# One pool of eight PSUM banks for every matmul output, and other durations in the order's model

**Profiler page.** The page is one execution under the profiler, slowest core; times in us unless marked ns, Lnnn a source line. Parts: engine busy times, 40 slices in busy tenths (PEclk is TensorE's granted clock), DMA queues, the critical chain, the costliest instruction groups (busy, mean ns, idle before and its releaser), DMA issues.

```text
span 2735.2 us, 39101 instructions; the slowest of 8 cores (2694.2 to 2735.2 us)
## 1 busy us (share of the span) xinstructions
PE 2480.7 (91%) x13666; PEld 1246.3 (46%) x13666; DVE 1738.0 (64%) x3043; ACT 1582.4 (58%) x2351; POOL 208.8 (8%) x567
## 2 busy tenths in 40 slices
PE   6888899978899989999999989999899998998797
PEld 4443345533445444454445444454444544454343
DVE  3765775738656486574865577664875658654654
ACT  4764774627746377472866377653785448742452
POOL 2101111101210011000100000000010000000010
PEclk9999999989999999999999999999999999999898
DMA  9969577896897857865445544545345453435343
GB/s 174 190 150 172 110 138 128 178 199 164 177 185 183 227 138 194 190 176 200 130 134 157 170 139 140 154 151 177 123 141 152 137 203 113 137 105 178 106 150 120
DMA packets 119709, 430.19 MB, mean 157 GB/s; under 512 B 13280, under 2 KB 13408, under 8 KB 119520
## 3 DMA queue, kind: packets, MB, share of 16 engines
q1 hardware_dynamic: 90000, 324.13, 35.7%
q0 software_dynamic: 29520, 103.56, 24.1%
HBM read 471.94 MB, written 59.24 MB: 194 GB/s over the span
## 4 chain that ended last, share of the span: by engine, by line
PE 68%; DMA 16%; ACT 10%; DVE 3%; issue 2%; POOL 0%; SPq 0%; ACTq 0%; POOLq 0%; DVEq 0%
PE pg L572 60%; DMA sb_wsl<-w_in 4%; PE pg L610 3%; DMA sb_xbf<-xT 2%; DMA sb_wsl<-scr_win 2%; PE pg L773 2%; DMA sb_wsl<-w_up 2%; DMA sb_wsl<-w_o 1%; ACT sb_resid L926 1%; ACT sb_xbf L846 1%; PE pg L901 1%; DMA scr_wug<-sb_wsl 1%; DMA sb_wsl<-w_b 1%; DVE sb_resid L725 1%; PE pd L663 1%
## 5 line engine op out<-in xcount | busy, mean ns | idle before, releaser
L572 PE MATMUL pg<-sb_xbf,sb_wsl 128*128 128x512 bf16 x6400 | 1486.7, 388 | 153.4 <-DMA sb_wsl<-w_in 35.5
L572 PEld LDWEIGHTS pg<-sb_xbf,sb_wsl 128*128 128x128 bf16 x6400 | 623.1, 99 | 918.3 <-issue 250.6
L572 PE MATMUL pg<-sb_arena,sb_wsl 128*128 128x512 bf16 x1408 | 311.8, 379 | 0.5 <-DMA sb_wsl<-w_dn 0.4
L823 DVE SCALAR_TENSOR_TENSOR sb_t32a<-sb_t32a,pg 128x512 f32<-128x512 f32 x96 | 66.0, 687 | 259.5 <-PE pg L572 259.5
L572 PEld LDWEIGHTS pg<-sb_arena,sb_wsl 128*128 128x128 bf16 x1408 | 136.8, 98 | 162.4 <-issue 2.5
L880 DVE SCALAR_TENSOR_TENSOR sb_t32b<-sb_gs,sb_cst,sb_t32b 128x512 f32<-128x512 f32 x176 | 131.9, 750 | 118.9 <-ACT sb_t32b L878 118.4
L817 ACT ACTIVATE sb_t32a<-pg 128x512 f32<-128x512 f32 x96 | 57.1, 597 | 239.9 <-PE pg L572 237.0
L874 ACT ACTIVATE sb_gs<-pg 128x512 f32<-128x512 f32 x176 | 104.2, 592 | 145.3 <-PE pg L572 139.6
L891 DVE TENSOR_TENSOR sb_arena<-pg,sb_t32b 128x512 bf16<-128x512 f32 x176 | 121.2, 689 | 76.6 <-PE pg L572 76.0
L875 POOL COPY sb_cy<-sb_gs 128x2 f32<-128x2 f32 x176 | 51.6, 293 | 1345.8 <-ACT sb_gs L874 1345.6
L675 DVE SCALAR_TENSOR_TENSOR sb_sh<-sb_sh,sb_el,pd 128x128 f32<-128x128 f32 x384 | 132.0, 344 | 29.0 <-PE pd L663 25.0
(11 more groups left out here) (149 smaller groups left out, 3371.3 us busy)
## 6 DMA issues: line engine op xcount, KB each, us to landing
sb_wsl<-scr_win SPq DMA_DIRECT2D x196, 512.0 KB, 4.3
sb_wsl<-scr_wug SPq DMA_DIRECT2D x66, 512.0 KB, 4.1
sb_wsl<-w_in POOLq DMA_DIRECT2D x60, 512.0 KB, 10.1
sb_wsl<-w_up POOLq DMA_DIRECT2D x55, 512.0 KB, 7.0
sb_wsl<-scr_wuv SPq DMA_DIRECT2D x55, 512.0 KB, 3.6
sb_wsl<-scr_wdn SPq DMA_DIRECT2D x40, 512.0 KB, 3.7
scr_win<-sb_wsl SPq DMA_DIRECT2D x32, 512.0 KB, 8.9
sb_resid<-xT SPq DMA_DIRECT2D x32, 512.0 KB, 7.7
```

The source lines that it names most:

```text
L572: last = e.matmul(out, lhsT=slot[:, k * 256 + j * 128:k * 256 + (j + 1) * 128], rhs=rhs3[:, k0 + k, :], start=(k0 + k == 0), stop=(k0 + k ...
L823: fw.dve([TH, v], [TH], lambda e, v=v, th=th: e.scalar_tensor_tensor(out=th, in0=th, scalar=1.0, in1=v.ap[:], op0=ALU.add, op1=ALU.mult), ...
```

**Timings so far.**

- time, median of 3: 2726.98 us (2726.39 to 2727.12)
- profiled execution: time: 2736.76 us
- profiled execution: span of the slowest core, core 6: 2735.2 us
- spans of the eight cores: 2694.2 to 2735.2 us
- granted TensorE clock, core 6: 0.968

**Task.**

```python
D_MODEL = 1024; BATCH = 8; SEQ = 4096; D_FF = 2816   # chunks of 64, 8 heads of 128
h = x @ w_in                                   # (B,T,8192)
u, v, q, f_pre, i_in, og, g_a, g_b = jnp.split(h, splits, axis=-1)
y_a = sgu_mixer(gelu(u), gelu(v), ...)         # u * (W_s LN(v) + b), 128-position blocks
y_b = hgrn2_mixer(q, f_pre, i_in, og, ...)     # S_t = diag(f_t) S_{t-1} + (1-f_t) i_t^T; o_t = S_t^T q_t
merged = sigmoid(g_a) * (y_a @ w_branch[0]) + sigmoid(g_b) * (y_b @ w_branch[1])
x = layer_norm(ALPHA * x + merged @ w_out, ...)
ffn = (gelu(causal_dwconv3(x @ w_gate)) * (x @ w_val)) @ w_down
ple = sigmoid(x @ ple_w_gate) * (p @ ple_w_proj)
x = layer_norm(ALPHA * x + ffn + ple, ...)
```

**Change tried.** All eight banks now form the one pool `GEN`, and the state products, outputs and transposes draw from it too; a transpose writes the first half of an f32 bank seen as bf16. The costs that the simulated order uses are altered: each ScalarE operation by +0.085 us, each VectorE operation by +0.03 us, a few sizes, the issue of a DMA from 0.07 to 0.36 us (SyncE) and from 1.0 to 1.1 us (GpSimd), and the modelled DMA rate from 320 to 330 or 300 KB per us. `PERIOD` goes from 310 to 300. What each instruction computes stays as it was.

```diff
--- before.py
+++ after.py
@@ -23,7 +23,7 @@
 NSLOT_H = 2
 NSLOT_R = 3
 NSLOT_B = 3
-PERIOD = 310.0
+PERIOD = 300.0
 H_KEY = (-85.0, -25.0, 15.0, 80.0)
 H_SPAN = 40.0
 B_KEY, B_SPAN = 0.0, 170.0
@@ -83,6 +83,10 @@
 class Op:
     __slots__ = ("eng", "ins", "outs", "fn", "cost", "key", "tset", "dsem", "nbytes", "n", "succ", "indeg",
                  "rt", "alloc", "uses", "pre", "gate", "st", "end")
+
+
+def q_cast(op):
+    return op.eng == "pool"
 
 
 class FW:
@@ -214,16 +218,16 @@
         return self._record("pe", ins, outs, fn, n * (cols / 2400.0 + 0.0025))
 
     def act(self, ins, outs, fn, n=512, ptrs=0, tset=None):
-        return self._record("act", ins, outs, fn, 0.13 + n / 1200.0 + 0.093 * ptrs, tset)
+        return self._record("act", ins, outs, fn, 0.215 + n / 1200.0 + 0.093 * ptrs, tset)
 
     def dve(self, ins, outs, fn, n=512, cost=None):
-        return self._record("dve", ins, outs, fn, cost if cost is not None else 0.16 + n / 960.0)
+        return self._record("dve", ins, outs, fn, (cost if cost is not None else 0.16 + n / 960.0) + 0.03)
 
     def pool(self, ins, outs, fn, cost):
         return self._record("pool", ins, outs, fn, cost)
 
     def dma(self, q, dsem, ins, outs, fn, nbytes, after=()):
-        return self._record(q, ins, outs, fn, 0.07 if q == "sp" else 1.0, None,
+        return self._record(q, ins, outs, fn, 0.36 if q == "sp" else 1.1, None,
                             dsem if callable(dsem) else (lambda d=dsem: d), nbytes, after)
 
     def hold(self):
@@ -313,7 +317,7 @@
             free[e] = st + cost
             if op.dsem is not None:
                 b = max(dma_free, st + 1.0)
-                dma_free = b + op.nbytes / 320000.0
+                dma_free = b + op.nbytes / (300000.0 if q_cast(op) else 330000.0)
                 end = dma_free + 1.2
             else:
                 end = st + cost + (0.17 if e == "pe" else 0.06)
@@ -474,10 +478,7 @@
         def ps(name, shape, dt):
             return es.enter_context(nc.psum_tensor(name, shape, dt))
 
-        GEN = Pool("pg", [ps(f"pg{i}", [128, TT], F32) for i in range(4)], True)
-        DP = Pool("pd", [ps(f"pd{i}", [128, TT], F32) for i in range(2)], True)
-        OP_ = Pool("po", [ps("po0", [128, TT], F32)], True)
-        TP = Pool("pt", [ps("pt0", [128, 1024], BF16)], True)
+        GEN = Pool("pg", [ps(f"pg{i}", [128, TT], F32) for i in range(8)], True)
 
         s_cst = sem("d_cst")
         s_bs = sem("d_bs")
@@ -638,13 +639,13 @@
                     fw.act([TA], [KT], lambda e, tA=tA, kt=kt: e.activation(out=kt, in_=tA, func=AF.Copy))
                     fw.dve([Q2, TB, LB], [Q2], lambda e, q2=q2, tB=tB, h=h: e.scalar_tensor_tensor(
                         out=q2, in0=q2, scalar=qsc[:, h:h + 1], in1=tB, op0=ALU.mult, op1=ALU.mult), n=560)
-                    pt = VT(TP)
+                    pt = VT(GEN)
                     fw.pe([KH, CONSTB], [pt], lambda e, kh=kh, pt=pt: [e.transpose(
-                        out=pt.ap[:, b * 128:(b + 1) * 128], in_=kh[:, b * 128:(b + 1) * 128], identity=ident[:]) for b in range(4)][-1], 128, 4)
+                        out=pt.ap[:].bitcast(BF16)[:, b * 128:(b + 1) * 128], in_=kh[:, b * 128:(b + 1) * 128], identity=ident[:]) for b in range(4)][-1], 128, 4)
                     fw.act([pt], [KAB], lambda e, ka=ka, pt=pt: e.activation(
-                        out=ka[0:64], in_=pt.ap[0:64, 0:512].rearrange("p (b c) -> p b c", c=128), func=AF.Copy))
+                        out=ka[0:64], in_=pt.ap[0:64, :].bitcast(BF16)[:, 0:512].rearrange("p (b c) -> p b c", c=128), func=AF.Copy))
                     fw.dve([pt, KAB], [KAB], lambda e, kb=kb, pt=pt: e.tensor_copy(
-                        out=kb[64:128], in_=pt.ap[64:128, 0:512].rearrange("p (b c) -> p b c", c=128)), n=300)
+                        out=kb[64:128], in_=pt.ap[64:128, :].bitcast(BF16)[:, 0:512].rearrange("p (b c) -> p b c", c=128)), n=256)
                     va = VT(GEN)
                     fw.pe([KT, Q2], [va], lambda e, va=va, kt=kt, q2=q2: [e.matmul(
                         va.ap[:, b * 128:(b + 1) * 128], lhsT=kt[:, b * 128:(b + 1) * 128],
@@ -653,7 +654,7 @@
                         out=at, in0=va.ap[:], in1=mask4[:].rearrange("p b t -> p (b t)"), op=ALU.mult))
                     fw.act([S32[h]], [SBH], lambda e, sbh=sbh, h=h: e.activation(out=sbh[:, 0, :], in_=s32[:, h, :], func=AF.Copy), n=128)
                     for half in range(2):
-                        vd = VT(DP)
+                        vd = VT(GEN)
 
                         def fd(e, vd=vd, half=half, ka=ka, kb=kb, s=s, ip=ip):
                             last = None
@@ -681,7 +682,7 @@
                     fw.act([vg], [TH], lambda e, v=vg, th=th: e.activation(out=th, in_=v.ap[:], func=AF.Tanh, scale=0.5), tset="G")
                     fw.dve([TH, vg], [OG], lambda e, v=vg, th=th, og=og: e.scalar_tensor_tensor(
                         out=og, in0=th, scalar=1.0, in1=v.ap[:], op0=ALU.add, op1=ALU.mult), n=560)
-                    vo = VT(OP_)
+                    vo = VT(GEN)
 
                     def fo(e, vo=vo, at=at, sbh=sbh, q2=q2, s=s, ip=ip):
                         last = None
@@ -794,7 +795,7 @@
             for tb in range(4):
                 fw.dve(G[4 * tb:4 * tb + 4] + [LNR], [VN[tb]], lambda e, tb=tb: e.tensor_scalar(
                     out=vn[:, tb, :], in0=vst[:, tb, :], scalar1=rsv[:, tb:tb + 1], scalar2=nmv[:, tb:tb + 1],
-                    op0=ALU.mult, op1=ALU.add), n=700)
+                    op0=ALU.mult, op1=ALU.add), n=622)
             for g in range(8):
                 vm = VT(GEN)
                 fw.pe(VN + [WST], [vm], lambda e, vm=vm, g=g: [e.matmul(
@@ -850,7 +851,7 @@
             for dj in range(KC):
                 fw.dve([R[dj], LB], [R[dj]], lambda e, dj=dj: e.tensor_scalar(
                     out=resid[:, dj, :], in0=resid[:, dj, :], scalar1=ag1[:, dj:dj + 1], scalar2=ab1[:, dj:dj + 1],
-                    op0=ALU.mult, op1=ALU.add), n=300)
+                    op0=ALU.mult, op1=ALU.add), n=367)
 
         out_ops = []
```

**Predicted.** TensorE was taken to set the time almost everywhere, busy 2480.7 of 2735.2 us. From 2727 us, minus 30 (banks), minus 10 (late data), plus 10 (given back) made 2697 us, between 2655 and 2742 us.

**Effect.** Run time went down by 1.0%.

| | before | changed |
|---|---|---|
| time, median | 2726.98 us | 2704.02 us |
| ratio to the kernel before, 95% interval | | 0.9898 (0.9876 to 0.9919) |
| profiled execution, time | 2736.76 us | 2696.43 us |
| span of the slowest core | 2735.2 us (core 6) | 2694.9 us (core 2) |
| mean span of the eight cores | 2711.9 us | 2678.4 us |

The changed kernel is 1.0% faster.

A forecast was written before the change was run, and what follows sets the result against it.

The forecast's parts named there:

- The limit: Whole kernel: only TensorE's idle time, 254.5 us in all, can be won; copies, matmuls and bytes stay the same.
- The term for the banks: TensorE's waits for banks not yet read out, some 50 us, 23.8 us behind L878: 30 us counted as gone.
- The term for the late data: TensorE's waits for late data, about 50 us, 28.2 us behind L846: the new order alone credited with 10 us.
- The term given back: Shared banks: projections can fill those that transposes, state products and outputs had to themselves, costing 10 us.
- The strongest rival: Planned order brings weights or attention data late: 45 us more waits, less 30 us of banks, 2742 us; slower given 0.23.

**Why the prediction was right, and where its sum was not.**

The main cause of the measured outcome, a kernel 1.0% faster, is the one forecast: TensorE, which sets the time, stood waiting for PSUM banks that ScalarE or VectorE had not yet read out, and with one pool of eight it does not. With every engine's order left as it was and only the banks redrawn from all eight, the kernel took 0.987 of its time (0.9833 to 0.9906), against 0.9898 (0.9876 to 0.9919) for the whole change; those waits fell from 58.4 to 1.5 us in the mean of the eight cores, and to 3.5 us with the whole change. The rest of the change alone, new durations and the shorter period with four separate pools, took 0.9997 (0.9975 to 1.0018).

The Trainium skill (Perfetto Trace Analysis, section Optimizing Tensor Performance, Matmuls) says that independent matmul groups should rotate through different banks so that reading one out overlaps the next group's matmuls. The traces agree, with 58.4 us of such waits before and 1.5 after the redraw. The same page (section Matmul Optimizations) asks that all eight banks be used. Here they were all in use before, so that alone does not tell this kernel from a better one; the number in the pool that the projections draw from does.

Point by point:

- **The limit.** Forecast: TensorE's idle time is all there is to win, and copies, matmuls and bytes do not change. Right of the work: matmuls of the largest group take 388 ns before and after, and DMA moves 430.19 MB in both. Not right of the idle time: TensorE's busy time fell as well, by 15 us on core 0 (under the sum, below).
- **The term for the banks**, forecast 30 of 50 us. The mechanism was right, the size was not: 55 us of 58 went (58.4 to 3.5 in the mean of the cores; on core 6, from which the 50 were counted, these waits are 58.4 us too). The prediction left some twenty standing and gave no ground for it. It let the projections run four groups of eight matmuls further ahead and priced that at 12 us, 388 ns for each matmul; but matmuls overlap: eight in a row took 1.89 us on core 6 before, so four groups are some 7.6 us. That is still three times the longest single wait behind the convolution's second read of its bank (L878), 2.3 us.
- **The term for the late data**, forecast 10 us less. Wrong in sign: the largest of these waits, for the normalised input that the feed-forward projections read (L846), went from 28.9 to 62.2 us. This is the step of the prediction that failed. It took the late data for something that only the order can touch. But a wait removed in front of a chain on other engines is partly paid again at its end: in the norm, VectorE and ScalarE set the pace, and TensorE now only arrives earlier. With the order unchanged that wait rose to 42.1 us by the redrawn banks alone. The six lines below show one norm of core 0: from the end of the last output matmul to the end of the normalised input it takes 20.0 us before and 20.0 us with the banks redrawn, and TensorE waits for its end 0.27 us before and 2.84 us after. In mid-kernel, from 1200 to 2400 us, some 12 of 37 us came back this way in the mean of the eight cores (this wait 1.9 to 13.8 us, the bank waits 37.6 to 0.6).
- **Planning with eight banks costs more than that.** With the pool of eight in the plan but old durations and period, the wait is 66.0 us and the ratio 0.9942 (0.9913 to 0.997), just outside the interval of the old order with redrawn banks (0.9833 to 0.9906). On core 0 the norm of the sixth tile then takes 21.5 us in place of 20.0, and TensorE has work for 11.6 us of it in place of 15.0. So the plan with eight banks leaves TensorE less to do during the norm and makes the norm itself a little longer; that this is how it loses is read from the trace, and no run isolates it. With the new durations, the order planned for four pools and then given redrawn banks took 0.988 (0.9853 to 0.9906), and the whole change beside it 0.9913 (0.9887 to 0.9939): it points the same way, but the intervals overlap.
- **The term given back**, forecast 10 us because projections might fill the banks of transposes, states and outputs. That crowding is hardly in the trace: in the mean of the cores the outputs' wait for the states rose by 4.3 us (7.4 to 11.7), and no bank wait of any weight is left. The give-back was larger, and came from the norm.
- **The sum.** 2697 us forecast, 2704.02 us measured. It came out near by luck, because errors cancel. In the mean of the cores the banks gave 55 us in place of 30, the normalised input took 33 us where 10 of gain were credited to late data, and the loads and the states for the output took 5 and 4 us; small waits make up the rest of the 18.3 us by which all waits fell (225.7 to 207.4). The mean span fell by 33.5 us, so busy time fell too. On core 0, with no matmul records missing, PE busy went from 2464.06 to 2448.95 us. An estimate of a part of this: before a stop the last matmul shows its whole 379 ns, and in a full stream one adds 216 ns ((1.89 us - 379 ns) / 7); core 0 has 109 waits in place of 142, and 33 x 163 ns is some 5 us. What makes the other 10 was not tested.
- **The strongest rival** of the prediction, a slower kernel with load waits a fifth longer and late data half longer, was half right: loads rose by 5% (93.1 to 97.7 us), the wait for the normalised input by far more than half, and still the banks were worth more.

The norm of the sixth tile on core 0 (start us, duration us): the last output matmuls, the last of the normalised input, and TensorE's first matmuls on it. The kernel before:

```profile
1885.70 13.98 PE L572 MATMUL pg<-sb_vn,sb_wsl 128*128 128x512 bf16 x64
...
1918.18 1.52 ACT L846 ACTIVATE sb_xbf<-sb_resid,sb_cst 128x512 bf16<-128x512 f32 x2 [0.39 <-DVE sb_resid L729]
...
1919.85 1.89 PE L572 MATMUL pg<-sb_xbf,sb_wsl 128*128 128x512 bf16 x8 [0.27 <-ACT sb_xbf L846]
```

The order of before with the banks redrawn, where L593 is L572 and L867 is L846:

```profile
1884.76 13.98 PE L593 MATMUL pg<-sb_vn,sb_wsl 128*128 128x512 bf16 x64
...
1917.24 1.52 ACT L867 ACTIVATE sb_xbf<-sb_resid,sb_cst 128x512 bf16<-128x512 f32 x2 [0.39 <-DVE sb_resid L750]
...
1918.91 1.89 PE L593 MATMUL pg<-sb_xbf,sb_wsl 128*128 128x512 bf16 x8 [2.84 <-ACT sb_xbf L867]
```

TensorE's waits from 1200 to 2400 us (line, what it waited for, us in total, times, longest), the kernel before, core 6. The rows on L878, L591, L804, L777 and L702 add up to 36.6 us with one of 2.1 us on L591 and one of 0.4 us on L777 that are left out here:

```profile
PE pg L572 <- ACT sb_t32b L878: 19.5, 13, 2.3
...
PE pg L572 <- ACT sb_ft L591: 4.8, 3, 2.0
PE pg L572 <- DVE sb_t32a L804: 4.8, 4, 1.5
...
PE pg L773 <- ACT sb_arena L777: 3.3, 3, 1.1
...
PE pg L572 <- ACT sb_xbf L846: 1.9, 3, 1.4
PE pg L572 <- ACT sb_ft L702: 1.7, 1, 1.7
```

The same stretch with the order of before and the banks redrawn, core 0; L867 is L846, and L825 is L804, the only one of the five that is left:

```profile
PE pg L593 <- ACT sb_xbf L867: 16.0, 4, 6.1
...
PE pg L593 <- DVE sb_t32a L825: 0.4, 1, 0.4
```

**What to carry to other kernels.**

Read from the waits who ends them: where the releaser writes nothing that the waiting matmul reads, look for a buffer that is missing: here a partition of the banks cost 58 us of waits though all eight were in use. Look at the releaser's neighbours too, since a few waits in the norm stood with the instruction behind the one that wrote the input. Before crediting the removed waits in full, look at which chain on other engines the faster engine meets next; here some 12 of 37 us removed in mid-kernel came back there with the order unchanged, and 25 of 36 with the changed kernel's order. And try a change of allocation on a fixed order: it separates the buffers from the plan, and here the old plan with new banks (0.987) was no slower than the new plan (0.9898), within their intervals.

**What the runs showed of the hardware that was not expected.**

A wait of 7.5 us costs more than 7.5 us. In the changed kernel's windows on core 2 (length; busy us of PE, PEld, DVE, ACT and POOL; granted clock; DMA share; GB/s) the granted clock of the 5 us after such a wait is 0.72, and it was 1.00 in the 10 us before it:

```profile
1300.00:1310.00 10.00, 9.94 (x74) 6.25 (x73) 6.88 (x14) 8.36 (x13) 0.00 (x0) 1.00 0.39 118
1310.00:1317.50 7.50, 0.00 (x0) 0.00 (x0) 7.50 (x14) 7.50 (x13) 0.00 (x0) 0.73 0.14 54
1317.50:1322.50 5.00, 4.96 (x19) 2.05 (x20) 2.64 (x7) 3.36 (x5) 0.19 (x1) 0.72 0.02 3
1322.50:1330.00 7.50, 7.45 (x48) 3.57 (x46) 6.74 (x14) 5.82 (x9) 1.87 (x5) 1.00 0.27 93
```

TensorE had stood still, and for part of the next 5 us it ran at 1.2 GHz in place of 2.4. The timeline of TensorE on that core has sixteen matmuls after such a wait at 1317.55 and at 1626.61 us, and sixteen at full clock at 1428.69 us:

```profile
1317.55 4.97 PE L573 MATMUL pg<-sb_xbf,sb_wsl 128*128 128x512 bf16 x16 [7.55 <-ACT sb_xbf L847]
...
1428.69 3.62 PE L573 MATMUL pg<-sb_xbf,sb_wsl 128*128 128x512 bf16 x16
...
1626.61 5.73 PE L573 MATMUL pg<-sb_xbf,sb_wsl 128*128 128x512 bf16 x16 [7.53 <-ACT sb_xbf L847]
```

The wait cost 1.35 us more than its length the first time and 2.1 us the second. On core 0 of the changed kernel, where no matmul record is missing, all ten waits of over 5 us were followed by sixteen such matmuls, which took 5.04 to 6.56 us. The bank waits of the kernel before had this price only at times: on core 6 eight matmuls took 1.89 us behind a wait of 2.31 us for L878 (at 1631.72 us, granted clock 1.00), and 3.57 us behind one of 2.27 us (granted clock 0.52):

```profile
1954.12 3.57 PE L572 MATMUL pg<-sb_xbf,sb_wsl 128*128 128x512 bf16 x8 [2.27 <-ACT sb_t32b L878]
```
